# Up products of four FFNs in seven block products instead of eight, on split 32-bit operands

## The edit

In 21 of the 22 up parts of an FFN the product of weights (2 x 2 blocks: a and b, upper and lower half of the 1024 input channels) and x (2 x 2 blocks: upper and lower channels, left and right half of the tokens) is made by seven block products instead of eight, by Strassen's scheme. Four sums of weight blocks are formed by GpSimd for every part; the seven operands on the weights' side, 4 x 128 columns each, are split by ScalarE and VectorE. The seven operands on the side of x are formed once per FFN and now hold the norm's factor, so this factor has to be known before part 1. Four of the sums behind the products are left to accumulation in PSUM; three bank contents are copied out by ScalarE on the way (`hold`), and VectorE adds or multiplies those with what the banks hold later. The first part is made with native 32-bit matmuls, without pieces, on x times the gain, and the mean of squares and the spreading of the norm's factor lie inside it. The passes are (8, 8, 6) instead of (12, 10), so the results of the down products are added to x three times instead of two. In the down products the three matmuls per product stay.

The diff, cut to its core. Of the lines that it removes only the first is shown; the others are in the listing above.

```diff
--- before.py
+++ after.py
...
@@ -211,11 +211,27 @@
         pages_t = placed("pages_t", [128, G_SIZE])
         h_hi, h_lo = over("h_hi", "h", 0, [128, NK, T]), over("h_lo", "pages_t", 0, [128, NK, T])
-        GC = 12
...
         h_raw = pages_t[:, NK * T + 8192:NK * T + 8192 + 4 * T].rearrange("p (i t) -> p i t", i=4)
+        QW, XW = 4 * 128, 4 * HALF
+        hg = pages_t[:, 0:NK * T].rearrange("p (c t) -> p c t", c=NK)
+        xq_hi_t = over("xq_hi_t", "pages_t", 0, [128, 7 * XW])
+        xq_lo_t = over("xq_lo_t", "pages_t", 7 * XW, [128, 7 * XW])
+        four = lambda v: v.rearrange("p (k t) -> p k t", k=4)
+        xq_hi = [four(xq_hi_t[:, a:a + XW]) for a in (4 * XW, 5 * XW, 6 * XW, 0, XW, 2 * XW, 3 * XW)]
+        xq_lo = [four(xq_lo_t[:, XW * i:XW * i + XW]) for i in range(7)]
...
         rinv = ns[:, 4 * T:5 * T]
         sq_sum = h_raw[:, 3]
+        up_a, up_b, up_u, up_v = ns[:, 0:T], ns[:, 3 * HALF:4 * HALF], ns[:, T:3 * HALF], ns[:, 2 * T:5 * HALF]
+        x12, x21 = four(ns[:, 2 * T:2 * T + XW]), four(arena_t[:, 12 * T:12 * T + XW])
...
+        PASSES = ((0, 8), (8, 8), (16, 6))
+        FIRST_SET = (1, 1, 0, 1)
+        MEAN_AT = (3, 2, 1, 2)
+        WSUM_OF = {4: 0, 2: 1, 3: 2, 6: 3}
...
+        def up_weights(base, u):
+            v = slot(up_step(base, u), 2, NK, 256)
+            at = slice(128 * (u % 2), 128 * (u % 2) + 128)
+            return v[:, 1, 0:4, at], v[:, 1, 4:8, at], v[:, 0, 0:4, at], v[:, 0, 4:8, at]
+        def up_raw(base, u, s):
+            if s in (0, 1, 5):
+                return up_weights(base, u)[(0, 1, 9, 9, 9, 3)[s]]
+            return wsum[WSUM_OF[s]]
+        def up_pieces(s):
+            v = wq[s].rearrange("p (i k n) -> p i k n", i=2, k=4)
+            return v[:, 0], v[:, 1]
...
+            def first_part():
+                pe.wait_ge(weights_in[base % 2], 32 * (base // 2 + 1))
+                if f in (1, 3):
+                    pe.wait_ge(down_free, DOWN_BASE[r] - 1)
+                if f == 2:
+                    pe.wait_ge(evac, evac_at(1, NF - 1, 4) + 1)
+                b, v = up_bank(f, 0), slot(base, 2, NK, 256)
                 for k in range(NK):
+                    if k == MEAN_AT[f]:
+                        pe_mean(pe, r)
+                    if k == MEAN_AT[f] + 1:
+                        pe_spread(pe, r)
+                    pe.wait_ge(h_ready, NK * r + k + 1)
                     for ab in range(2):
+                        for s in range(2):
+                            mm = pe.matmul(ps[:, b + 2 * ab + s, 0:HALF], v[:, ab, k, 0:128],
+                                           hg[:, k, HALF * s:HALF * s + HALF], start=(k == 0), stop=(k == NK - 1))
+                mm.then_inc(prod_done, 1)
...
+            def up(u, i=0):
+                b = up_bank(f, u)
+                for s, at in enumerate((0, 1, 0, 2, 0, 2, 0)):
+                    pe.wait_ge(wq_lo_ready, up_split(f, u, s) + 1 + 14 * i)
+                    if u == 1:
+                        pe.wait_ge(xn_ready, xn_at(f, 6 + s) + 1)
+                    if s in (2, 4, 5):
+                        pe.wait_ge(held, held_at(f, u, (0, 0, 0, 0, 1, 2)[s]) + 1 + 6 * i)
+                    if s == 6:
+                        pe.wait_ge(evac, evac_at(f, u, 1) + 1 + 10 * i)
+                    hi, lo = up_pieces(s)
+                    for k in range(4):
+                        for q, (w, v) in enumerate(((hi, xq_hi[s]), (hi, xq_lo[s]), (lo, xq_hi[s]))):
+                            mm = pe.matmul(ps[:, b + at, 0:HALF], w[:, k], v[:, k],
+                                           start=(k == 0 and q == 0 and s in (0, 1, 3)), stop=(k == 3 and q == 2),
+                                           skip_group_check=True)
+                    mm.then_inc(prod_done, 1)
...
+                hi, lo = down_pieces(p, c)
+                pe.wait_ge(wq_lo_ready, down_split(f, p, c) + 1 + moved)
+                if c >= 2:
+                    pe.wait_ge(down_free, DOWN_BASE[r] + 8 * p + c - 1 + moved)
+                b = down_bank(f, p, c)
                 for k in range(n):
                     if c == 0 and k == n - 1:
+                        pe.wait_ge(gated_ready, NF * f + k0 + n)
+                    for q, (w, v) in enumerate(((hi, g_hi), (hi, g_lo), (lo, g_hi))):
+                        for s in range(2):
...
+                if p == 0:
+                    first_part()
+                    pe.wait_ge(down_free, DOWN_BASE[r])
+                    pe.wait_ge(held, 64 * f + 1)
+                    up(1)
+                    u0, count = 2, 3
                 else:
+                    pe.wait_ge(evac, evac_at(f, k0 - 1, 4) + 1)
+                    up(k0)
+                    pe.wait_ge(down_free, DOWN_BASE[r] + 8 * p)
+                    up(k0 + 1)
+                    u0, count = k0 + 2, (n - 2) // 2
+                with pe.Fori(0, count) as i:
+                    for j in range(2):
+                        if u0 == 2 and j == 0:
+                            pe.wait_ge(evac, evac_at(f, 0, 2) + 1 + 10 * i)
+                        else:
+                            banks_free(u0 + j, i)
+                        up(u0 + j, i)
+                pe.wait_ge(evac, evac_at(f, k0 + n - 2, 4) + 1)
+                pe.wait_ge(gated_ready, NF * f + k0 + n - 1)
+                down(0, p)
+                down(1, p)
+                if f == 3 and p == 2:
                     for c in range(2, NK):
+                        down(c, p)
                         for t in range(2):
                             flip_y(pe, t, c - 2)
                     continue
                 with pe.Fori(0, 3) as i:
                     for j in range(2):
+                        down(2 + j, p, i * 2)
             pe.sem_inc(step_done, STEPS_FFN)
...
+        def act_wq_hi(act, f, u, s):
+            base = FFN_STEP[f]
+            n = up_step(base, u)
+            if s in (0, 1, 5):
+                act.wait_ge(weights_in[n % 2], 32 * (n // 2 + 1))
+            else:
+                act.wait_ge(wsum_ready, wsum_at(f, u, WSUM_OF[s]) + 1)
+            if u in (8, 16):
+                act.wait_ge(prod_done, down_prod(f, u // 8 - 1, 6 if s < 5 else 7) + 1)
+            elif u > 1:
+                act.wait_ge(prod_done, up_prod(f, u - 1, s) + 1)
+            elif f > 0:
+                if f == 2:
+                    act.wait_ge(prod_done, down_prod(1, 2, 7) + 1)
+                else:
+                    act.wait_ge(step_done, base)
+            act.copy(up_pieces(s)[0], up_raw(base, u, s)).then_inc(wq_hi_ready, 1)
+        def dve_wq_lo(dve, f, u, s):
+            hi, lo = up_pieces(s)
+            dve.wait_ge(wq_hi_ready, up_split(f, u, s) + 1)
+            dve.tensor_tensor(lo, up_raw(FFN_STEP[f], u, s), hi.bitcast(F32), ALU.subtract).then_inc(wq_lo_ready, 1)
...
+            def x_hi(s):
+                if s in (3, 5):
+                    act.wait_ge(wsum_ready, xdiff_at(f, s // 5) + 1)
+                else:
+                    act.wait_ge(xn_ready, xn_at(f, (0, 3, 5, 0, 4, 0, 2)[s]) + 1)
+                act.copy(xq_hi[s], x21 if s == 1 else xq_raw[s]).then_inc(xq_hi_ready, 1)
+            def hold(u, j, s, out):
+                act.wait_ge(prod_done, up_prod(f, u, s) + 1)
+                act.copy(out, ps[:, up_bank(f, u) + (0, 0, 2)[j], 0:HALF]).then_inc(held, 1)
+            def hold_first(u):
+                if u > 1:
+                    act.wait_ge(evac, evac_at(f, u - 1, 3) + 1)
+                hold(u, 0, 0, up_b[:, 0:HALF])
+            def hold_second(u):
+                hold(u, 1, 2, up_u)
+            def hold_seventh(u):
+                hold(u, 2, 3, up_v)
+            def silu(u):
+                if u:
+                    act.wait_ge(evac, evac_at(f, u, 2) + 1)
+                else:
+                    act.wait_ge(evac, evac_at(f, 0, 0) + 1)
+                act.activation(up_a, up_a, ACT.Silu).then_inc(sil_ready, 1)
+            def gated_hi(u):
+                act.wait_ge(evac, evac_at(f, u, 4 if u else 2) + 1)
+                act.copy(g_hi[:, u - PASSES[pass_of(u)][0]], up_a).then_inc(ghi_ready, 1)
+            hi(1, 2)
+            hi(1, 3)
...
+        def pool_ffn(po, f, u_to=NF, u_from=1):
+            base = FFN_STEP[f]
+            def combine(u, j, in0, in1, op):
+                if j == 0:
+                    n = up_step(base, u)
+                    po.wait_ge(weights_in[n % 2], 32 * (n // 2 + 1))
+                if u > 1:
+                    po.wait_ge(wq_lo_ready, up_split(f, u - 1, (4, 2, 3, 6)[j]) + 1)
+                if j in (1, 3):
+                    po.wait_ge(wsum_ready, wsum_at(f, u, j // 2) + 1)
+                po.tensor_tensor(wsum[j], in0, in1, op).then_inc(wsum_ready, 1)
+            for u in range(u_from, u_to):
+                a11, a12, a21, a22 = up_weights(base, u)
+                combine(u, 0, a21, a22, ALU.add)
+                combine(u, 1, wsum[0], a11, ALU.subtract)
+                combine(u, 2, a11, a21, ALU.subtract)
```

(182 more changed lines are left out.)

451 lines of the change are left out of this document (191 added, 260 removed).

## What the kernel has to compute

```python
def _rmsnorm(x, g):
    xf = x.astype(jnp.float32)
    y = xf * lax.rsqrt(jnp.mean(xf * xf, axis=-1, keepdims=True) + EPS)
    return (y * g.astype(jnp.float32)).astype(x.dtype)

def _swiglu(x, w_in, w_out):
    a, b = jnp.split(x @ w_in, 2, axis=-1)
    return (jax.nn.silu(a) * b) @ w_out
...
    for l in range(DEPTH):
        x = x + 0.5 * _swiglu(_rmsnorm(x, norm_g[l, 0]), w_ffn_in[l, 0], w_ffn_out[l, 0])
        h = _rmsnorm(x, norm_g[l, 1])
...
```

## Baseline

| what | value |
| --- | --- |
| time, median of 3 runs | 2548.76 us (2547.11 to 2552.78) |
| profiled execution, span | 2547.0 us |
| TensorE busy | 2446.3 us, 96% |
| VectorE busy | 1088.5 us, 43% |
| ScalarE busy | 658.8 us, 26% |
| GpSimd busy | 379.8 us, 15% |
| mean granted TensorE clock | 0.966 |

### Its profile

How to read it: one execution, slowest core, us unless ns; L and a number is a source line. 1 busy time by engine, 2 the same in 40 slices (tenths; PEclk the granted TensorE clock), 3 DMA queues, 4 the chain that set the end, 5 groups by cost and what they waited for, 6 DMA issues and landing times.

```text
span 2547.0 us, 45302 instructions
## 1 busy us (share of the span) xinstructions
PE 2446.3 (96%) x19122; PEld 2288.8 (90%) x19122; DVE 1088.5 (43%) x1602; ACT 658.8 (26%) x952; POOL 379.8 (15%) x470
## 2 busy tenths in 40 slices
PE   7999999999999999999999999899897889999999
PEld 7999998998669999999999999898555569999999
DVE  5442443421455443345443343312663455442443
ACT  3211123322133221112321122223552333221122
POOL 1000002400041000001000000314765710000001
PEclk9999999998989999999999999898999989999999
DMA  5223212213023422322222321131305843322311
GB/s 182 76 75 119 72 63 75 101 67 86 30 78 101 149 99 83 100 66 87 95 91 75 99 87 63 53 102 58 101 2 179 236 99 117 100 74 91 99 58 61
DMA packets 216825, 232.41 MB, mean 91 GB/s; under 512 B 13641, under 2 KB 203514, under 8 KB 216472
## 3 DMA queue, kind: packets, MB, share of 16 engines
q1 hardware_dynamic: 205760, 201.76, 24.9%
q0 software_dynamic: 10912, 28.48, 3.6%
HBM read 220.89 MB, written 13.55 MB: 92 GB/s over the span
## 4 chain that ended last, share of the span: by engine, by line
PE 89%; DVE 3%; issue 3%; POOL 2%; DMA 1%; POOLq 1%; ACT 1%; SPq 0%; DVEq 0%
PE ps L363 63%; PE ps L1153 6%; PE ps L1138 3%; PE ps L2082 3%; PE ps L2097 2%; PE ps L1252 1%; POOL ring L1985 1%; PE ps L2182 1%; PE ps L2195 1%; POOLq L2010 1%; PE ps L2213 1%; DMA ring<-in_w_ffn_in_dram 1%; PE ps L1278 1%; PE ps L1315 1%; PE ps L2165 1%
## 5 line engine op out<-in xcount | busy, mean ns | idle before, releaser
L363 PE MATMUL ps<-h_hi,w_split 128*128 128x272 f32 x5632 | 939.2, 288 | 14.2 <-DVE h_lo L627 8.7
L363 PEld LDWEIGHTS ps<-h_hi,w_split 128*128 128x128 f32 x5632 | 797.3, 188 | 15.7 <-DVE w_split L445 10.2
L363 PE MATMUL ps<-h_lo,w_split 128*128 128x272 f32 x2816 | 584.3, 289 | 0.0
L363 PE MATMUL ps<-g_hi,w_split 128*128 128x272 f32 x2816 | 467.6, 287 | 0.0
L363 PEld LDWEIGHTS ps<-h_lo,w_split 128*128 128x128 f32 x2816 | 443.1, 189 | 0.0
L363 PEld LDWEIGHTS ps<-g_hi,w_split 128*128 128x128 f32 x2816 | 396.7, 188 | 0.0
L438 ACT CAST w_split<-ring 128x2048 fp32r<-128x2048 f32 (+2 forms) x149 | 249.2, 1672 | 364.5 <-PE ps L363 364.5
L445 DVE TENSOR_TENSOR w_split<-ring,w_split 128x2048 fp32r<-128x2048 f32 (+2 forms) x152 | 306.1, 2014 | 46.6 <-ACT w_split L438 45.4
L363 PE MATMUL ps<-g_lo,w_split 128*128 128x272 f32 x1408 | 291.3, 288 | 0.0
L458 ACT ACTIVATE ns<-ns 128x544 f32<-128x544 f32 x88 | 58.0, 659 | 821.8 <-DVE ns L485 821.8
L485 DVE TENSOR_TENSOR ns<-ps,ns 128x544 f32<-128x544 f32 x88 | 63.8, 724 | 476.9 <-PE ps L363 476.0
(11 more groups left out here) (440 smaller groups left out, 2585.9 us busy)
## 6 DMA issues: line engine op xcount, KB each, us to landing
ring<-in_w_ffn_in_dram SPq DMA_DIRECT2D x88, 1024.0 KB, 7.4
ring<-in_w_ffn_out_dram SPq DMA_DIRECT2D x48, 768.0 KB, 4.9
ring<-in_w_in_even_dram SPq DMA_DIRECT2D x13, 1024.0 KB, 5.1
pages_t<-in_cache_nsa_kv_dram SPq DMA_DIRECT2D x80, 128.0 KB, 2.2
pages_t<-in_cache_nsa_kv_dram SPq DMA_DIRECT2D x160, 64.0 KB, 3.7
ring<-in_w_ffn_out_dram SPq DMA_DIRECT2D x16, 512.0 KB, 5.5
ring<-in_w_in_odd_dram SPq DMA_DIRECT2D x8, 768.0 KB, 5.3
pages_t<-in_cache_nsa_kv_dram POOLq DMA_DIRECT2D x48, 128.0 KB, 4.1
```

The source lines that it names most:

```text
L363: mm = pe.matmul(ps[:, b + s, 0:HALF], w, v[:, HALF * s:HALF * s + HALF], start=first and q == 0, stop=last and q == 2)
```

## A guess before measuring

The prediction took TensorE to bound the FFN stages, with VectorE and ScalarE idle more than half of the time. Its terms, -126 - 19 - 10 + 50 + 48 = -57 us, gave 2490 us, range 2440 to 2560.

## Measured

The kernel now needs 1.3% less time.

The change makes the kernel 1.3% faster: 2516.42 us (median; 2513.99 to 2518.37) against 2550.77 us, ratio 0.9868 with a 95% interval of 0.9845 to 0.9892. That is 34 us less, where the 1008 matmuls that it saves are worth some 127 us at 0.126 us each.

The account below looks back on a forecast made before the run.

Parts of the forecast that it names:

- Saved matmuls: In 21 of 22 up parts of each of four FFNs, 84 matmuls instead of 96: 1008 fewer, -126 us.
- The native first part: First up part of each FFN as 32 native matmuls: 7.4 us instead of 12.05, about -19 us for four.
- VectorE and GpSimd in turns: In the up parts, VectorE and GpSimd take turns: 0.6 us of waiting per part, +50 us.
- The x blocks: Forming and splitting seven x blocks behind the norm, about 20 us of VectorE, costs 12 us per FFN, +48 us.
- Earlier start of the first products: First products of the FFNs no longer wait for split pieces: about -10 us.
- The strongest rival: Turns complete, PSUM reads too: 12.6 us in all 84 parts, +173 instead of +50, about 2615 us; slower had 0.18.

## Looking back

### Why the prediction was right in the sum and wrong in its terms

The forecast was 2490 us (2440 to 2560), 57 us faster; measured were 2516.4 us, 34 us faster. The saving of the matmuls was right, and with it the direction. That the sum came as near as it did was luck: the steady parts came out some 50 us better than forecast, since TensorE waits for nothing there, and the heads of the FFNs (parts 0 and 1) some 65 us worse.

**What the change did.** It saves 12 of 96 matmuls in 84 up parts. In 80 of these, all but the first Strassen part of each FFN, the saving arrives in full: a part takes 10.59 us instead of 12.05, 117 us for all. Three quarters of it are given back at the head of each FFN: parts 0 and 1 take 196.2 us instead of 108.5 over the four FFNs, 87.7 us more. The main cause is the queue of VectorE behind the norm. The x blocks of the scheme need the norm's factor, which the kernel before could multiply in behind the products; now four scaled blocks, two sums on VectorE, two on GpSimd and seven splits of 1088 columns stand between the factor and the products of part 1. VectorE is busy for 20.1 us of part 1, and TensorE needs 10.59 us for the same matmuls elsewhere. From the norm's factor to the start of part 2 it is 34.1 us in each of the four FFNs, with VectorE busy throughout. With the sums and pieces of four of the seven blocks left out, at the same number of matmuls, these 34.1 us fell to 23.3, and 43 us came off in all (2473.0 us). With 12 of the 32 native matmuls of the first part left out, 5.5 us per FFN, they stayed at 34.1, TensorE's wait for VectorE grew by 5.49 us in each FFN, and no time that the runs can show came off: 2512.2 us against 2516.4.

**Saved matmuls, forecast -126 us.** Right: 10.59 / 84 = 0.126 us each, and 80 parts gave 117 us. The four first Strassen parts, forecast to gain 6 us, lie in the heads.

**The native first part, forecast -19 us.** Wrong in sign as a price of TensorE's work, by 29 us. The step took four records of one span for four native matmuls and so 0.23 us for one. A native 32-bit matmul leaves two records: the first parts of the four FFNs are 4 x 32 matmuls in the program and 256 records in the trace. Eight take 3.67 us when nothing else interrupts, 0.459 us each, so the part costs 14.7 us of TensorE against 12.05 before, +11 us for four. The profile of the kernel before could have shown it: the 22 matmuls of the mean stood there as 28 + 16 = 44 records. Little of the 29 us is in the measured time, though: behind the norm's factor VectorE's queue covers the native matmuls, as the run without 12 of them shows. Only 48 of the 128 lie ahead of the factor, so 48 x (0.459 - 0.23) = 11 us is the most that the wrong price cost. The Trainium skill, "FP8 and Floating Point Precision", section "TensorE Precision Notes", gives four passes for true 32-bit. The ratio of 0.459 to 0.126 us for the same columns is 3.6, near that.

**VectorE and GpSimd in turns, forecast +50 us, 0.6 us in every part.** The mechanism was right, the size wrong: in the 80 steady parts it measured nothing, every one of them runs at TensorE's pace. The room is small. With 63 instead of 84 matmuls a part still takes 10.21 us, VectorE busy throughout, so what VectorE and GpSimd need in turns, forecast as 12.6 us less an overlap, is 10.2 us and lies 0.4 us below TensorE's 10.59. With GpSimd's sums taken away as well the part falls to 7.99 us. At the heads, where VectorE is the bound, the turns do cost: GpSimd's two x blocks 4.6 us per FFN (34.1 to 29.5 without them), its weight sums 3.2 (34.1 to 30.9 in the run without them), 31 us in the four FFNs. What was left open in the forecast, whether reads of PSUM take part in the turns, the timeline after answers: an addition or a product of a PSUM bank and an SBUF tile ran in its normal 0.42 us beside a GpSimd sum, and the split behind it, which reads SBUF twice, waited.

```profile
1246.32 0.42 DVE L745 TENSOR_TENSOR ns<-ns,ps 128x272 f32<-128x272 f32 x1
1246.66 1.43 DVE L561 TENSOR_TENSOR wq_t<-arena_t,wq_t 128x512 fp32r<-128x512 f32 x1
...
1246.06 1.49 POOL L684 TENSOR_TENSOR arena_t<-ring 128x512 f32<-128x512 f32 x1
```

(VectorE and GpSimd of the kernel after, FFN 2; the plain duration of such a split is 0.68 us.) All parts show the same. Below are the shortest, median and longest duration in ns of two VectorE operations on 272 columns: the product that reads a PSUM bank, and the one that reads SBUF twice. Most of both kinds ran while GpSimd was at a sum.

```profile
L745 DVE TENSOR_TENSOR ns<-ns,ps x84: 422/425/431, 79.6 to 2463.6; 128x272 f32<-128x272 f32 x84
L743 DVE TENSOR_TENSOR ns<-ns x84: 431/1524/1558, 78.2 to 2463.2; 128x272 f32<-128x272 f32 x84
```

The Trainium skill, "SBUF — State Buffer", section "SBUF: two separate sides", states this as an exclusive lock, taken for a whole instruction by GpSimd or, against a GpSimd operation that reads SBUF, by a VectorE operation with two SBUF inputs; this trace agrees.

**The x blocks, forecast +48 us (12 per FFN).** The mechanism was right and the size too small; this is the term that was most off. Heads and their parts as forecast, -19 for native products, -6 for the matmuls saved in part 1 and +48, come to +23 us; measured are +87.7. The step set some 20 us of VectorE's work on the x blocks against one TensorE part of 10.5 us. These 20 us were near: 13 operations of 1.20 us and 4.6 us of turns make 20.2. But it doesn't stand alone in the queue. By the starts of the rows some 10 us are splits of weights for parts 1 and 2 and the read-outs of parts 0 and 1, and 3 to 4 us are turns with GpSimd's weight sums. Together they make the 34.1 us from the norm's factor to part 2. No run took the weight splits out of this queue, so their share is read from the rows and not shown by a run.

Two smaller things lie ahead of the factor. In the first FFN the squares of x now wait for the constants, and TensorE waited 6.5 us for their sum; with this undone part 1 began 4.8 us sooner. The other is TensorE's clock. The same instructions ahead of the factor took 11.2 us in FFN 1, at a granted clock of 1.00, and 14.4 us in FFN 3, at 0.76. In FFN 0 it was 0.67 over 26.0 us, which bounds the loss there at 8.6 us. So the clock cost at most 12 us, and behind the factor nothing, since the 34.1 us are the same at 0.85 and at 0.95. How much of the 8.6 us fell on time in which TensorE waited anyway was not separated.

**Earlier start of the first products, forecast -10 us.** It measured 5 us, in the first FFN (17.35 against 22.32): TensorE's wait of 8.7 us for split pieces went, but the first product now waits 3.2 us for the weights to land.

**The strongest rival, 12.6 us in every part and 2615 us,** did not come. It counted PSUM reads as part of the turns, and took 0.69 us for a split of 512 columns where the starts of such splits lie 0.60 us apart.

### What to carry to other kernels

A scheme that saves products but has its operands' sums behind a value that used to be multiplied in late moves a fixed cost to the head of every stage: here 22 us per FFN against 29 saved. So the head has to be priced with everything in VectorE's queue in order, not with the new work alone as a lump against TensorE's next part. Before VectorE and GpSimd share a stage, add up what reads SBUF twice on VectorE and all of GpSimd's work, leave out what reads PSUM, and compare with TensorE's pace; here seven splits of 0.60 us, a product of 0.35, the low piece of the gate of 0.64 and four GpSimd sums of 1.28 come to an estimate of 10.3 us by the rows after, where 10.2 was measured and TensorE needs 10.59. And before a cost is taken from records of the trace, count them against the matmuls of the program.

### What was not expected of the hardware

- A native 32-bit matmul of 272 columns takes 0.459 us and stands in the trace as two records; one on split pieces takes 0.126 us, so three of these (0.38 us) are quicker than one native.
- The price of turns for VectorE was 3.3 us per part of 10.2 (51.05 against 34.79 us for the same 66 operations), more than half of the 5.8 us per part that GpSimd was busy.
- TensorE's clock fell to the lower level (half) behind the waits at the heads: in part 1 of FFN 0, behind 7.1 us of waiting, the first products came at 0.227 us each, the later ones of the same part at 0.126. It cost no time there: VectorE's queue took 34.1 us at every granted clock seen.
